# Seven of eight slabs of each up-projection with the weights as the stationary operand

**Profiler page.** The page is one execution under the profiler, slowest core; times in us unless marked ns, Lnnn a source line. Parts: engine busy times, 40 slices in busy tenths (PEclk is TensorE's granted clock), DMA queues, the critical chain, the costliest instruction groups (busy, mean ns, idle before and its releaser), DMA issues.

```text
span 2659.8 us, 28544 instructions
## 1 busy us (share of the span) xinstructions
PE 2562.0 (96%) x11536; PEld 2087.0 (78%) x11536; DVE 1692.0 (64%) x2183; ACT 1196.4 (45%) x1641; POOL 6.6 (0%) x16
## 2 busy tenths in 40 slices
PE   3999999999998999999999989999999999999998
PEld 2777777787776888888888868878778888888887
DVE  6788798988885765554545555546655455454555
ACT  3533445443346434434434455445554444343443
POOL 0000000000000000000000000000000000000000
PEclk9999999999999999999999999999999999999999
DMA  7767445778885776555555535534545555555553
GB/s 310 287 266 294 175 158 209 284 300 324 341 307 205 276 279 227 180 197 186 184 199 180 190 140 183 191 129 144 185 156 179 194 186 189 193 187 189 192 188 143
DMA packets 78403, 566.98 MB, mean 213 GB/s; under 512 B 8736, under 2 KB 8864, under 8 KB 9792
## 3 DMA queue, kind: packets, MB, share of 16 engines
q1 hardware_dynamic: 76896, 555.99, 57.3%
q0 software_dynamic: 1376, 9.17, 0.9%
HBM read 563.02 MB, written 2.10 MB: 212 GB/s over the span
## 4 chain that ended last, share of the span: by engine, by line
PE 80%; DVE 9%; ACT 3%; DMA 2%; issue 1%; DVEq 0%; ACTq 0%
PE ps L774 25%; PE ps L771 25%; PE ps L772 25%; DVE wl L1336 3%; DMA raw<-stream_in 2%; DVE ACC L1351 2%; PE ps L819 1%; ACT wh L1007 1%; PE ps L807 1%; ACT M L1129 1%; PE ps L956 1%; DVE TMP L1469 1%; DVE M L1473 1%; PE ps L932 0%; DVE M L1475 0%
## 5 line engine op out<-in xcount | busy, mean ns | idle before, releaser
L1336 DVE TENSOR_TENSOR wl<-raw,wh 128x1024 fp32r<-128x1024 f32 x851 | 1003.0, 1221 | 653.0 <-ACT wh L1007 652.4
L1007 ACT ACTIVATE wh<-raw 128x1024 fp32r<-128x1024 f32 x851 | 853.3, 1051 | 988.2 <-PE ps L774 765.4
L771 PE MATMUL ps<-wh,HT 128*128 128x512 f32 x2016 | 803.5, 399 | 23.3 <-ACT wh L1007 10.4
L774 PE MATMUL ps<-wl,HT 128*128 128x512 f32 x2016 | 792.6, 393 | 6.6 <-DVE wl L1336 6.4
L772 PE MATMUL ps<-wh,HT 128*128 128x512 f32 x2016 | 788.9, 391 | 0.0
L774 PE MATMUL ps<-wl,U 128*128 128x512 f32 x1376 | 538.2, 391 | 5.4 <-DVE wl L1336 5.4
L771 PE MATMUL ps<-wh,U 128*128 128x512 f32 x1376 | 542.4, 394 | 0.0
L772 PE MATMUL ps<-wh,U 128*128 128x512 f32 x1376 | 536.3, 390 | 0.0
L771 PEld LDWEIGHTS ps<-wh,HT 128*128 128x128 f32 x2016 | 381.1, 189 | 106.6 <-issue 14.4
L774 PEld LDWEIGHTS ps<-wl,HT 128*128 128x128 f32 x2016 | 380.1, 189 | 100.2 <-DVE wl L1336 19.9
L772 PEld LDWEIGHTS ps<-wh,HT 128*128 128x128 f32 x2016 | 381.2, 189 | 78.0 <-issue 1.9
(11 more groups left out here) (221 smaller groups left out, 1139.4 us busy)
## 6 DMA issues: line engine op xcount, KB each, us to landing
raw<-stream_in SPq DMA_DIRECT2D x527, 1024.0 KB, 4.8
M<-rows_in POOLq DMA_DIRECT2D x6, 1024.0 KB, 5.5
X<-x_in POOLq DMA_DIRECT2D x1, 2048.0 KB, 16.0
y_out<-X SPq DMA_DIRECT2D x4, 512.0 KB, 2.6
raw<-stream_in SPq DMA_DIRECT2D x1, 640.0 KB, 3.4
raw<-stream_in SPq DMA_DIRECT2D x1, 512.0 KB, 3.5
CT<-consts_in POOLq DMA_DIRECT2D x1, 376.0 KB, 7.0
CAUS<-masks_in POOLq DMA_DIRECT2D x1, 192.0 KB, 17.2
```

Of the source, the lines that this page charges most:

```text
L771: e.matmul(o, ah, H[:, c:c + bw], start=k == k0, stop=False)
L774: ins = e.matmul(o, ah, L[:, c:c + bw], start=False, stop=end)
L1007: e.activation(H, raw[n % RAW][:, c:c + w], ACT.Copy).then_inc(*hi.tick(p))
L1336: e.tensor_tensor(L, raw[n % RAW][:, c:c + w], H.bitcast(F32), ALU.subtract).then_inc(*lo.tick(p))
```

**Starting point.**

| | before |
|---|---|
| time, median of 3 runs (lowest to highest) | 2663.47 us (2659.34 to 2663.53) |
| profiled execution: its own time / its span | 2661.55 us / 2659.8 us |
| granted TensorE clock, mean | 0.991 of full speed |
| PE (matmul) busy | 2562.0 us, 96% |
| PEld (weight load) busy | 2087.0 us, 78% |
| DVE (VectorE) busy | 1692.0 us, 64% |
| ACT (ScalarE) busy | 1196.4 us, 45% |
| PE share of the chain that ended last | 80% |
| 16 DMA engines, mean rate | 213 GB/s |

**Reference program.**

```python
# first block
h = _rmsnorm(x, g_pre_ffn[l]) * (1.0 + sc2) + sh2
f = jnp.square(jax.nn.relu(h @ w_ff1[l])) @ w_ff2[l]      # 2048 -> 8192 -> 2048
x = x + gt2 * _rmsnorm(f, g_post_ffn[l])
...
# second block
h = _rmsnorm_2(x, norm_mlp_pre[layer])
u = jnp.square(jax.nn.relu(h @ w_up[layer]))
x = x + _rmsnorm_2(u @ w_down[layer], norm_mlp_post[layer])
```

**Modification.** For every up slab but the first of each network (`fu00`, `gu00`), 14 slabs in all, the chunk holds 128 output features with all 16 contraction blocks in place of 1024 features with two of them. The weights are now the stationary operand and the activations move: per contraction block one matmul of the high weights with the high and low activations side by side (512 columns) and one of the low weights with the high activations (256 columns). The two halves of the first product are added at evacuation, in steps of 128x256: copy of one half (ScalarE), add, relu and square (VectorE), high part into `U` (ScalarE), low part into `U` (VectorE, in the work of the next chunk). The task `gm` is no longer queued for these slabs. Down slabs, and the order of slabs, stay as they were; the stream has the same bytes in another order.

```diff
--- before.py
+++ after.py
@@ -65,9 +65,17 @@
             SLABS[f"{_b}d{_g}{_s}"] = (_w2, 1024 * _s, 1024, 16 * _g, 16 * _g + 16)
 
 
+def tall(name):
+
+    return name[0] in "fg" and name[1] == "u" and name[2:] != "00"
+
 def slab_chunks(name):
 
     _, _, width, k0, k1 = SLABS[name]
+    if tall(name):
+        return [[list(range(8)), list(range(8, 16))] for _ in range(width // 128)]
     per = max(1, 1024 // width)
     pieces = [list(range(k, min(k + per, k1))) for k in range(k0, k1, per)]
     return [pieces[i:i + 2] for i in range(0, len(pieces), 2)]
@@ -112,6 +120,8 @@
     if kind == "s":
         return [("w_ada", 2 * i + t, D * part + 512 * name, 512) for t in range(2) for part in range(2)]
     w, c0, width, _, _ = SLABS[name]
+    if tall(name):
+        c0, width = c0 + 128 * i, 128
     return [(w, k, c0, width) for piece in slab_chunks(name)[i] for k in piece]
 
 
@@ -212,7 +222,7 @@
 
     events = plan()
     items, pieces, parts = [], [], {}
-    side, held, pending = deque(), deque(), []
+    side, held, pending, tiles = deque(), deque(), [], deque()
     at = {"pos": 0, "ring": 0, "done": None}
     slots = [None] * RING
 
@@ -242,7 +252,7 @@
 
     def split_piece(n, j, room=None):
         _, name, i = events[n]
-        width = SLABS[name][2]
+        width = 128 if tall(name) else SLABS[name][2]
         chunk = slab_chunks(name)[i]
         if room is None:
             slot, before = at["ring"] % RING, slots[at["ring"] % RING]
@@ -320,9 +330,17 @@
             due = list(pending)
             pending.clear()
             ps = [p for m in range(n, n + many) for p in parts[m]]
+            while tiles:
+                add("tilelow", *tiles.popleft())
             if width < 128:
                 add("thin", name, ps)
                 at["done"] = ps[-1]
+            elif tall(name):
+                add("tile", name, ps, i)
+                at["done"] = ps[-1]
+                add("tileout", name, i)
+                tiles.append((name, i))
+                steps(max(1, rate // 2))
             else:
                 for t in range(2):
                     for b in range(nb):
@@ -394,7 +412,8 @@
                     add("row", f, 0)
                 else:
                     run(f"{f}u{g}{s}")
-                later("gm", f, g, s)
+                if not tall(f"{f}u{g}{s}"):
+                    later("gm", f, g, s)
             for s in range(2):
                 hooks = None
                 if (g, s) == (3, 1):
@@ -672,6 +691,11 @@
     def cl_float(t, k0):
         return {(0, 0): TMP[:, :], (0, 4): RT[:, 0:256], (1, 0): QKT[:, :], (1, 4): RT[:, 256:512]}[t, k0]
 
+    def tile_place(name, i):
+
+        k = 8 * int(name[3]) + i
+        return ("u", name[0], int(name[2]), k), M[:, 2048 + 256 * (i % 4):2304 + 256 * (i % 4)], U[:, k]
+
     def turn_place(task, seg):
 
         kind = task[0]
@@ -797,6 +821,26 @@
                     ins = e.matmul(o, L[:, c], a[:, 0, :], start=False, stop=k == 15)
                 ins.then_inc(*gemm.tick(("piece", p), *([(name, 0, 0)] if p == ps[-1] else [])))
             free[0] = [(evac_a, (name, 0, 0))]
+
+        def tile(name, ps, i):
+
+            o = bank[i % 4]
+            for s, k in free[i % 4]:
+                e.wait_ge(*s(k))
+            for p in ps:
+                H, L = piece_memory(p)
+                for j, k in enumerate(pieces[p]["ks"]):
+                    for t in range(2):
+                        a, ready = lhs(name, k, t)
+                        e.wait_ge(*halves(ready))
+                    c = slice(128 * j, 128 * j + 128)
+                    e.wait_ge(*hi(p))
+                    e.matmul(o[:, :], H[:, c], a.rearrange("p h n -> p (h n)"), start=k == 0, stop=False)
+                    e.wait_ge(*lo(p))
+                    ins = e.matmul(o[:, 0:256], L[:, c], a[:, 0, :], start=False, stop=k == 15)
+                ins.then_inc(*gemm.tick(("piece", p), *([(name, i)] if p == ps[-1] else [])))
+            free[i % 4] = [(evac_v, (name, i))]
 
         def column_sums(n):
             e.wait_ge(ones_set, 1)
@@ -987,6 +1031,8 @@
                 bank_mm(*what)
             elif kind == "thin":
                 thin(*what)
+            elif kind == "tile":
+                tile(*what)
             elif kind == "colsum":
                 column_sums(*what)
             elif kind == "turn":
@@ -996,6 +1042,7 @@
 
     def scalar(e):
         tmp = [None]
+        ztile = [None] * 4
 
         def split(p):
             n, before = pieces[p]["n"], pieces[p]["before"]
@@ -1280,6 +1327,16 @@
                 e.wait_ge(*turned(("p", "A", 7)))
             e.activation(PB[0:w, 0:256], bank[0][0:w, 0:256], ACT.Copy).then_inc(*evac_a.tick((name, 0, 0)))
 
+        def tile_out(name, i):
+            key, z, d = tile_place(name, i)
+            e.wait_ge(*gemm((name, i)))
+            if ztile[i % 4] is not None:
+                e.wait_ge(*halves(ztile[i % 4]))
+            ztile[i % 4] = key
+            e.activation(z, bank[i % 4][:, 256:512], ACT.Copy).then_inc(*evac_a.tick((name, i)))
+            e.wait_ge(*evac_v((name, i, "u")))
+            e.activation(d[:, 0, :], z, ACT.Copy).then_inc(*high.tick(key))
+
         def column_sums(n):
             if events[n][0] == "s":
                 tmp[0] = summed, (n, 1)
@@ -1303,6 +1360,8 @@
                     tmp[0] = mixed, (int(what[0][2]), what[1], what[2])
             elif kind == "thin":
                 thin(*what)
+            elif kind == "tileout":
+                tile_out(*what)
             elif kind == "colsum":
                 column_sums(*what)
             elif kind == "xnorm":
@@ -1703,6 +1762,19 @@
                 e.wait_ge(*s(k))
                 e.tensor_tensor(dst, p, dst, ALU.add).then_inc(*evac_v.tick((name, t, b)))
 
+        def tile_out(name, i):
+            _, z, _ = tile_place(name, i)
+            p = bank[i % 4]
+            e.wait_ge(*evac_a((name, i)))
+            e.tensor_tensor(z, p[:, 0:256], z, ALU.add).then_inc(*evac_v.tick((name, i)))
+            e.wait_ge(*evac_v((name, i)))
+            e.scalar_tensor_tensor(z, z, 0.0, z, ALU.max, ALU.mult).then_inc(*evac_v.tick((name, i, "u")))
+
+        def tile_low(name, i):
+            key, z, d = tile_place(name, i)
+            e.wait_ge(*high(key))
+            e.tensor_tensor(d[:, 1, :], z, d[:, 0, :].bitcast(F32), ALU.subtract).then_inc(*halves.tick(key))
+
         def total(c, t):
             e.wait_ge(*squared((products_of(c)[1], t, 1)))
             e.tensor_reduce(RS[:, 2 + t:3 + t], SS[:, 4 * t:4 * t + 4], AX_X, ALU.add).then_inc(*stat.tick(("sum", c, t)))
@@ -1753,7 +1825,8 @@
         e.tensor_tensor(c, c, TMP[:, 0:16], ALU.mult).then_inc(*silu.tick("c"))
         tmp[0] = silu, "c"
         stages = {"split": split, "ada": ada, "colsum": column_sums, "xnorm": x_norm, "evac": evac, "product": product_of,
-                  "total": total, "total2": total_end, "update": update, "norm": norm, "low": low}
+                  "total": total, "total2": total_end, "update": update, "norm": norm, "low": low, "tileout": tile_out,
+                  "tilelow": tile_low}
         tasks = {"turnx": turn_x, "gm": turn_const, "mix": turn_const, "latents": turn_latents, "rest": turn_rest,
                  "ki": ki, "kr": kr, "index": index, "attention": attention, "rot": rotary, "rope": rope,
                  "srow": scale_row}
```

**Forecast.** The prediction took TensorE to bound the feed-forward networks: 2663.5 us less 25 us of transposes, with products unchanged and loads and evacuation hidden, summed to 2638 us. It predicted 2639 us, range 2630 to 2672 us.

**After the run.** Run time stayed within half a per cent, down by 0.15%.

| | before | after |
|---|---|---|
| time, median (lowest to highest), 20 runs each | 2662.85 us (2659.09 to 2666.16) | 2658.31 us (2655.73 to 2664.31) |
| span of the profiled execution, mean granted clock | 2659.8 us, 0.991 | 2656.3 us, 0.992 |
| matmuls | 11,536 | 12,208 |
| PE busy | 2562.0 us | 2556.4 us |
| PEld busy | 2087.0 us | 2107.8 us |

The ratio of after to before is 0.9985, with a 95% interval of 0.9978 to 0.9992. The change is a small gain of 0.15%, in the class "within 0.2%" that the forecast had given a chance of 0.06, and about 20 us of the forecast gain are missing.

What follows compares the result with a forecast made beforehand.

Steps and rivals of the forecast that it cites:

- TensorE bounds the feed-forward networks: In the feed-forward network TensorE is busy all the time, VectorE 53 us and ScalarE 41 us of 100.
- 56 transposing steps cost 0.44 us each, 25 us: 14 changed slabs with four transposing steps each lose 56 steps of 0.44 us, 25 us, all on the path.
- The distance that was read, to 2181.24 us: Across one transposing step, 2180.57 to 2181.24 us, read as 0.67 us between two products instead of 0.23 us.
- The products stay at 44 us a slab: In changed slabs 98,304 columns stream as before, at 0.23 us per 512-column and 0.11 us per 256-column matmul.
- just fits: In changed slabs, half of all loads, taken at 0.11 us each, hide behind a short matmul of 0.11 us.
- Evacuation and splits fit beside a tile: Per tile of 5.5 us, VectorE needs about 3.6 us and ScalarE 2.9 us with the splits; no new stall to speak of.
- Half of the 0.6 to 0.7 us of 512 columns: Evacuation steps of 256 columns were priced at half the 0.6 to 0.7 us that 512 columns take.
- The margin of about 1 us in the chain: From tile end over evacuation to first split piece takes about 4 us, fitting a 5.5 us tile with about one spare.
- The strongest way to the other side: In changed slabs, loads occupying 0.19 us add 143 us, ending near 2780 us; 0.02 us exposed costs 36 us, giving 2674 us.

**Why the prediction was right about the transposes and wrong about the loads.**

The forecast was 2639 us from 2663.5 us, with a range of 2630 to 2672 us. Measured were 2658.31 us against 2662.85 us. The range held the time, but the gain was 4.5 us and not 24.

**The main cause of the small gain:** in the changed slabs a load of 128 stationary columns lies behind a matmul of only 256 moving columns and does not hide there. A pair of a 512- and a 256-column matmul takes 0.353 us (three pairs 1.06 us) where the columns alone need 0.340 us. Over the 1,792 pairs this is about 22 us: the changed slabs took 638.8 us, and 616.9 us in a kernel that loaded 64 columns instead of 128 and computed only half of their features. These 22 us take back most of what the dropped transposes gave. With only the operand that loads behind the short matmul cut to 64 columns, and the 128-column load left behind the long one, the pair takes 0.34 us and the kernel 2639.00 us.

- **TensorE bounds the feed-forward networks: right.** It is busy all the time in the changed slabs, and its new matmuls waited 0.5 us in all.
- **56 transposing steps cost 0.44 us each, 25 us: right, a little low.** Leaving out three of every four transposes alone gave 18.3 us (2643.11 against 2661.42 us), 0.109 us for each of the 168. The distance that was read, to 2181.24 us, ends at the start of a load and not of a matmul; from the matmul at 2180.57 us to the second product behind the step at 2181.47 us are 0.90 us, where two distances take 0.45 us, so the step comes out the same. Two down slabs without their four steps fell from 88.3 to 86.4 us, 0.47 us a step, so 27 us in all. The prediction left out that the products behind a step are slow for a while: behind the step at 2180.81 us, nine distances of starts sum to 2.09 us (2181.47 to 2183.56), 0.232 us each in place of 0.227 us.
- **The products stay at 44 us a slab, as the moving columns are the same: this step failed.** They went to 128 x 0.353 = 45.2 us in all but the first changed slab of each network. The step took a load at 0.11 us, which "just fits" behind a short matmul of 0.11 us, and so put its exposure at nothing. Both figures were carried over from other places. The 0.11 us of the short matmul came from a narrow slab whose loads have 64 columns. The 0.11 us of the load came from one that began beside the last of four 128-column transposes. Where each 512-column matmul was cut in two of 256, so that every load of 128 columns lay behind 256 moving columns, starts were 0.120 us apart and the kernel took 2669.97 us. So 0.120 stands against 0.113 us: a deficit of 7 ns, about half of the 13 ns if it adds to a pair as it does to that stream. Why such a load takes 0.120 us there stays open.
- **The rest of the 13 ns** is a delay that the exposed load brings with it, and it shows on the long matmuls (0.237 us to the next start, in the changed slabs, against 0.227 us). With eight long matmuls and then eight short ones in place of alternation, a block took 0.350 us and the kernel 2651.43 us; the short ones stood at 0.119 us, but the long ones behind them at 0.231 us. It goes away with the exposed load (0.34 us a pair once 64 columns are loaded there); what holds the long matmuls back was not found.
- **Evacuation and splits fit beside a tile: right.** VectorE rose to 63% (31.70 of 50 us) and ScalarE to 47% in the changed slabs, and the new matmuls waited 0.5 us. Half of the 0.6 to 0.7 us of 512 columns was too little for one step of 256 columns: these took 0.38 us (ScalarE's copy of a half) and 0.42 us (VectorE's add, ScalarE's high part). The margin of about 1 us in the chain was not measured.
- **The strongest way to the other side**, a load partly exposed by 0.02 us, was named as a possible loss of 36 us. It is the mechanism that came, at two thirds of that size (13 ns a pair). It was given as a tail and belonged in the sum.

The balance: 56 x 0.47 = 27 us gained and 22 us lost make a net gain of 5 us. The profiled execution of after came to the first network 1.5 us later than that of before (first product at 792.3 against 790.7 us), and the two differ by 3.5 us; the medians differ by 4.5 us.

The Trainium skill, "TensorE: Matmul & The Clock Gate", section "LDWEIGHTS (loading the stationary operand)", puts a load at its columns divided by 1.2, in ns, which gives an estimate of 107 ns for 128. The trace agrees for the load behind the transposes (0.11 us) and not for loads beside a stream of 256-column matmuls, at 0.120 us; there the measurement decides. "Perfetto Trace Analysis", section "Identifying the Most-Contended Engine", of the Trainium skill advises to judge TensorE's headroom by the busy share of the loads, beside the share of peak FLOP/s, and not by that of the matmuls. Matmuls are indeed at 100% in every variant here. But the share of the loads did not tell the exposed load either: 87% in the changed kernel (43.35 of 50 us), 89% (44.26 of 50 us) with the 64-column load behind the short matmul, where nothing was lost, and 100% both with only short matmuls at 0.120 us and in a slab of 64-column loads at 0.113 us. The distance of starts decides.

**What to carry to other kernels.**

Turning a product round keeps the moving columns but not the number of loads: count, for each load, the moving columns of the matmul that runs beside it. With float32r operands here, a load of 128 columns hid behind 512 moving columns and not behind 256, and 7 ns too few came with 13 ns lost. Take the price of a pair from a place with the same two sizes; where the margin is a few ns and there are 1,792 of them, put the exposed case into the sum.

**What the runs showed of the hardware that was not expected.**

- A load of 128 columns took 0.11 us behind transposes of 128 columns and 0.120 us in a stream of 256-column matmuls; with loads of 64 columns the streams ran at 0.227 us for 512 moving columns and 0.113 us for 256.
- The cost may begin before a load is longer than the matmul beside it. In the kernel before, a narrow slab with 80 columns to load and 256 moving columns took 0.116 us a matmul (47 distances, 278.56 to 284.02 us, at a granted clock of 1.00), 3 ns more than the one with 64. In proportion to the 0.11 to 0.12 us of 128 columns such a load would take about 0.07 us, an estimate, and fit easily. So "exposed" says where the cost arises, not how; no run followed this.

```profile
278.56 0.28 PE L794 MATMUL ps<-HT,wh 128*80 128x256 f32 x1
...
284.02 0.28 PE L797 MATMUL ps<-HT,wl 128*80 128x256 f32 x1
```

- Behind a stretch with short matmuls, the next long ones are slow for a while: 0.231 us each behind eight short ones, and 0.232 us behind the transposes of the kernel before, where 0.227 us is usual. Timeline of before; the first row shown is the ninth matmul behind the one at 2181.47 us, and from here on the distances are 0.22 to 0.23 us:

```profile
2183.56 0.39 PE L772 MATMUL ps<-wh,HT 128*128 128x512 f32 x1
2183.79 0.39 PE L774 MATMUL ps<-wl,HT 128*128 128x512 f32 x1
2184.01 0.39 PE L771 MATMUL ps<-wh,HT 128*128 128x512 f32 x1
```

- The same stream of pairs has two steady rhythms. In the first changed slab of the second network, where transposing steps of the unchanged slab ahead lie between the pairs until 2005.3 us, three pairs took 1.04 us (2009.91 to 2010.95) and not 1.06 us, 0.347 us each, as 0.227 + 0.120 us would give. Timeline of after; no run tried to hold this rhythm in the other slabs:

```profile
2009.91 0.39 PE L839 MATMUL ps<-HT,wh 128*128 128x512 f32 x1
...
2010.26 0.39 PE L839 MATMUL ps<-HT,wh 128*128 128x512 f32 x1
...
2010.61 0.39 PE L839 MATMUL ps<-HT,wh 128*128 128x512 f32 x1
...
2010.95 0.39 PE L839 MATMUL ps<-HT,wh 128*128 128x512 f32 x1
```
